# Reordering VectorE's and ScalarE's work ahead of the MLP in a streaming encoder layer

## The chip, the cores and the metric

The kernel runs on eight cores of one Trainium2 chip, with the same program on each. A core has TensorE (PE, matrix products), VectorE (DVE), ScalarE (ACT), GpSimd (POOL) and SyncE (SP, which issues most transfers); each runs its own instructions in program order, and they wait for one another by semaphores. TensorE writes into eight PSUM banks. The metric is the device time in microseconds of the slowest core.

## The reference

One layer of a streaming encoder, on four new streams of 4096 frames (16 learned meta tokens ahead of each) and on eight running streams of 64 frames:

```
z = rmsnorm(x) @ w_in;  xr, gate, glu_v, glu_g = split(z)          # 4 x 512 columns
xc = causal_conv4(xr);  r, i = sigmoid(heads(xc))                   # RG-LRU branch
a  = exp(-8 r softplus(-lambda));  h_t = a_t h_(t-1) + sqrt(1 - a_t^2) i_t xc_t
y_rnn  = h * gelu(gate)
v  = glu_v * sigmoid(glu_g);  y_conv = silu(layernorm(causal_conv31(v)))
x += [rmsnorm(y_rnn), rmsnorm(y_conv)] @ w_out
x += relu(rmsnorm(x) @ w_up)^2 @ w_down;   y = rmsnorm(x)
```

The states of the two convolutions and of h are outputs too.

## The kernel before

Each core has half of one new stream (2048 frames) and one running stream (64 frames). Where its half is the second, the state h at its start comes from a prefix of 2064 frames, for which only the RG-LRU branch up to h is computed. Features lie on the 128 partitions, frames along the row. The prefix goes in five tiles of up to 416 frames (q or r = 0 to 4), the main part in five of 400 or 428 (i or c = 0 to 4; recurrence r = 5 to 9).

There are two parts. Ahead of the MLP, a main tile is normed (`square_h`, `stat_h`, `rstd_h`, `norm_h`) and projected: `glu_h` with `glu_tanh` and `glu`, `gate_h` with `gelu`, `xr_h`. `turn` and `turn_copy` rearrange the GLU's output for the depthwise convolution, which runs in two blocks S = 0, 1 over 16 groups g (`dwconv`, `dw_evac`, `vc_cast`) with layer-norm statistics (`ln_tiles`); `build_wph` builds its 16 weight groups on VectorE. Prefix tile q goes through `square_p`, `stat_p`, `rstd_p` and `xr_p`. Recurrence tile r goes through `conv4`, `conv_bias`, `conv_cast`, `gates`, `gate_tanh`, `gate_u`, `exp_a`, `square_a`, `sqrt_m`, `gate_b` and `scan` (the last on VectorE); the loop over main tiles i = 0 to 2 carries recurrence tile r = i + 2 with it. xr and the gelu gate are spilled to DRAM (`spill`) and loaded again in the MLP part (`load_xr`, `load_gg`). Weights of the projections come as f32 in eight pieces (`load_wb`) and are multiplied by the norm's gain, four by ScalarE and four by VectorE (`fold_wb`), before the first `glu_h`. GpSimd issues the prefix loads (`load_xp`) and casts w_up and w_down to bf16 in DRAM, paced by TensorE's progress.

The MLP part then goes over the five main tiles: 32 up tiles, 8 down tiles, with the output projection of the next tile inside. The second convolution block's layer norm, silu and norm end in the first MLP tile; `spill_y(1)` writes its result, over whose buffer `square_x1(0)` then writes the squares that `stat_m(0)` sums.

The order is written out by hand for each engine. PSUM tiles ahead of the MLP take banks 0 to 5 in rotation, in the order of a list `tiles`, which names for each what frees it; a tile's matmuls wait for whoever read the tile six places back. Banks 6 and 7 sum the layer-norm statistics. SP's queue takes the loads and spills in program order, each with its waits, so that an instruction behind a waiting one waits too.

The lines that matter: TensorE L388 (`stat`), L405 (`stat_h(4)`), L410 (projections), L428 (`glu_h`'s first product), L467 (`dwconv`), L477 (`turn`), L497 (`ln_tiles`), L655 (down); ScalarE L684 (`fold_wb`), L703 (`square_h4`), L715 (`square_h`), L733 (`conv_bias`), L783 (`gelu`), L869 (`square_x1`); VectorE L1070 (`fold_wb`), L1087 (`square_p`), L1132 (`build_wph`), L1219 (`glu`), L1231 (`norm_h`), L1239 (`vc_cast`), L1282 (`y_conv`); SP L1587 (`spill_y`), L1630 (`load_wd`).

Of the kernel before, what the change touches and what calls it, by code (L numbers as in the profile page):

```python
# [103 lines left out]
def build_program():  # L104
# [24 lines left out]
    with contextlib.ExitStack() as es:  # L129
# [189 lines left out]
        for i in range(3):  # L319
            r = i + EARLY  # L320
            tiles += t_conv4(r)
            if i == 0:
                tiles += t_statH(0) + t_statP(3) + t_xrP(3)
            tiles += t_glu(i) + t_gates(r) + t_gate(i) + t_turn(i) + t_statH(i + 1)
            if i == 0:
                tiles += t_statP(4) + t_xrP(4)
            tiles += t_xrH(i)
        tiles += t_conv4(5) + t_dw(0, range(0, 4)) + t_glu(3) + t_gates(5) + t_dw(0, range(4, 8)) + t_gate(3) + t_turn(3) + t_dw(0, range(8, 12))
        tiles += t_statH(4) + t_xrH(3) + t_dw(0, range(12, 16))
# [45 lines left out]
        def _(e):  # L375
# [125 lines left out]
            def rms_c0(bs):  # L501
                n = SUP[0][1]
                e.wait_ge(a_mean, 1)
                for b in bs:
# [60 lines left out]
            for i in range(3):  # L565
                r = i + EARLY
                conv4(r)
                if i == 0:
                    stat_h(0)
                    stat_p(3)  # L570
                    xr_p(3)
# [4 lines left out]
                gates(r)  # L576
                gate_h(i)
                turn(i)
                stat_h(i + 1)
                if i == 0:  # L580
                    stat_p(4)
                    xr_p(4)
                xr_h(i)
            conv4(5)
            dwconv(0, range(0, 4))
            ln_tiles(0, [0, 1])
            glu_h(3)
            gates(5)
            ln_tiles(0, [2, 3])
            dwconv(0, range(4, 8))  # L590
            ln_tiles(0, [4, 5])
            gate_h(3)
            turn(3)
            ln_tiles(0, [6, 7])
            dwconv(0, range(8, 12))
            stat_h(4)
            ln_tiles(0, [8, 9])
            xr_h(3)
            ln_tiles(0, [10, 11])
# [7 lines left out]
            rms_c0([0, 1])  # L607
            turn(4)
            rms_c0([2, 3])
# [59 lines left out]
        def _(e):  # L669
# [235 lines left out]
            for r in range(EARLY):  # L905
# [14 lines left out]
                for j in range(4):  # L920
                    conv_bias(r + 1, j)
                fold_wb(r)
# [4 lines left out]
            tables(SET_LN)  # L927
            square_h(0)
            rstd_h(0)
            rstd_p(3)  # L930
            for i in range(3):
# [7 lines left out]
                for j in range(4):  # L939
                    gate_tanh(r, j)  # L940
                for j in range(4):
                    gelu(i, j)
                for k in range(2):
                    turn_copy(i, k)
                square_h(i + 1)
                tables(SET_LN)
                rstd_h(i + 1)
                if i == 0:
                    rstd_p(4)
                for j in range(4):  # L950
                    exp_a(r, j)
# [12 lines left out]
            for j in range(4):  # L964
                gelu(3, j)
            turn_copy(3, 0)
            turn_copy(3, 1)
            for g in range(8, 12):
                dw_evac(0, g)
            tables(SET_LN)  # L970
            for j in range(4):
                exp_a(5, j)
# [3 lines left out]
            for g in range(12, 14):  # L976
                dw_evac(0, g)
            sqrt_m(5)
            for g in range(14, 16):
# [4 lines left out]
            glu_tanh(4, 1)  # L984
            rstd_c(0)
            tables(SET_SILU)
            glu_tanh(4, 2)
            for g in range(0, 4):
                silu(0, g)
            glu_tanh(4, 3)  # L990
            square_yc0(0)
            for b in range(1, 4):
# [4 lines left out]
            for j in range(4):  # L997
                gelu(4, j)
            turn_copy(4, 0)
            turn_copy(4, 1)  # L1000
            square_yr(0)
            rstd_k(0)
# [64 lines left out]
        def _(e):  # L1067
# [284 lines left out]
            for r in range(EARLY):  # L1352
# [12 lines left out]
                if r == 1:  # L1365
                    fold_wb(2)
                    fold_wb(6)
            square_p(3)
            norm_h(0)
            fold_wb(3)  # L1370
            fold_wb(7)
            xr_p(3)
            for i in range(3):
                r = i + EARLY
                if i > 0:
                    for j in range(4):
                        conv_cast(r, j)
                    tail_x(r)
                for j in range(4):
                    glu(i, j)  # L1380
                gate_u(r)
                turn_copy(i, 2)
                turn_copy(i, 3)
                if i == 0:
                    square_p(4)
                    xr_p(4)
                xr_h(i)
                norm_h(i + 1)
                for h in range(2):
# [448 lines left out]
```

## Time and profile before

| | us |
|---|---|
| three runs: lowest, median, highest | 979.0, 984.75, 989.31 |
| the profiled execution | 981.9 |
| its slowest core, first to last instruction | 980.4 |
| all cores in it | 962.8 to 980.4 |

The profile is of the slowest core. A line of a wait names the engine and line that waited, who released it, the total, how often, and the longest.

### The profile page before, as it was taken

To read this page: it belongs to the slowest core of one execution; us is meant where nothing else is said; L and a number is where in the kernel's file an instruction comes from. 1 tells how busy PE (TensorE), PEld (TensorE's weight loads), DVE (VectorE), ACT (ScalarE), POOL (GpSimd) and SP (SyncE) were. 2 spreads that over 40 slices of the span, in tenths; PEclk is the share of its full clock that TensorE was granted. 3 is DMA by queue.
4 is the path that set the end of the run, shared out by engine and by line. 5 is a ranking of instruction groups with operands and counts; after the bars stand their busy time and mean duration, and the time that the engine had idled before them with its cause. 6 is when DMAs were issued, how large, how long until landed. Compare 5 with 4: busy or idle time off the path is not lost.

```text
span 980.4 us, 13720 instructions; the slowest of 8 cores (962.8 to 980.4 us)
## 1 busy us (share of the span) xinstructions
PE 840.6 (86%) x4580; PEld 453.5 (46%) x4580; DVE 479.6 (49%) x764; ACT 430.4 (44%) x670; POOL 63.0 (6%) x67
## 2 busy tenths in 40 slices
PE   1965986867696957899699999999999999999995
PEld 0432443434363436455355555555555554555552
DVE  6468257474523564657432565136742457224213
ACT  2685534535254675486332553137330572323201
POOL 0000000000000000012000120001200111001100
PEclk9977988989797987999799999999999999999998
DMA  8887457838453586967935587346944478356151
GB/s 238 171 212 148 61 105 185 122 86 114 125 73 102 116 178 140 243 212 173 243 126 180 175 239 263 129 137 197 265 176 172 155 203 258 145 186 200 46 200 72
DMA packets 64418, 161.03 MB, mean 164 GB/s; under 512 B 15968, under 2 KB 49248, under 8 KB 52064
## 3 DMA queue, kind: packets, MB, share of 16 engines
q1 hardware_dynamic: 56688, 137.66, 45.8%
q0 software_dynamic: 7664, 22.51, 15.7%
q8 instruction: 39, 0.64, 0.3%
q14 instruction: 27, 0.22, 0.1%
HBM read 161.00 MB, written 34.25 MB: 199 GB/s over the span
## 4 chain that ended last, share of the span: by engine, by line
PE 66%; DVE 11%; ACT 7%; DMA 6%; issue 5%; SPq 3%; DVEq 0%; ACTq 0%; POOLq 0%
PE ps L655 21%; PE ps L636 17%; PE ps L410 10%; PE ps L532 5%; PE ps L388 3%; DMA xall<-xT 3%; PE ps L467 2%; DVE ti L1148 2%; DMA r<-w_in_a 2%; DMA yc_spill<-xall 1%; PE ps L447 1%; DVE r L1132 1%; PE ps L428 1%; ACT xall L715 1%; DVE hn L1231 1%
## 5 line engine op out<-in xcount | busy, mean ns | idle before, releaser
L655 PE MATMUL ps<-r 128*128 128x428 bf16 (+1 forms) x1280 | 233.9, 342 | 6.0 <-DVE r L1463 6.0
L636 PE MATMUL ps<-hn,r 128*128 128x428 bf16 (+1 forms) x1280 | 235.4, 343 | 2.6 <-ACT hn L863 2.5
L655 PEld LDWEIGHTS ps<-r 128*128 128x128 bf16 x1280 | 124.2, 97 | 113.0 <-issue 8.8
L636 PEld LDWEIGHTS ps<-hn,r 128*128 128x128 bf16 x1280 | 125.0, 98 | 108.1 <-issue 6.0
L1027 ACT ACTIVATE r<-ps 128x428 f32<-128x428 f32 (+1 forms) x160 | 81.8, 521 | 126.5 <-PE ps L636 107.9
L1463 DVE TENSOR_TENSOR r<-ps,r 128x428 bf16<-128x428 f32 (+1 forms) x120 | 70.8, 596 | 100.1 <-ACT r L1027 100.0
L410 PE MATMUL ps<-hn,r 128*128 128x428 bf16 (+2 forms) x480 | 96.9, 358 | 18.0 <-DVE r L1219 15.3
L1559 POOL TENSOR_TENSOR r<-r 128x428 bf16<-128x428 f32 (+1 forms) x40 | 48.6, 1215 | 483.4 <-ACT r L1027 483.4
L410 PEld LDWEIGHTS ps<-hn,r 128*128 128x128 bf16 x480 | 48.3, 102 | 62.6 <-issue 27.6
L388 PE MATMUL ps<-xall,onesM 128*128 128x428 bf16 (+3 forms) x112 | 33.8, 466 | 47.4 <-DVE xall L1078 18.5
L1312 DVE TENSOR_TENSOR ps<-ps,rsH 128x428 f32<-128x428 f32 (+1 forms) x24 | 14.6, 607 | 93.7 <-PE ps L655 93.7
L532 PE MATMUL ps<-r 128*128 128x428 bf16 (+1 forms) x320 | 58.2, 341 | 1.6 <-DVE r L1191 1.6
L863 ACT ACTIVATE hn<-xall,cvec_s 128x428 bf16<-128x428 f32 (+1 forms) x40 | 25.7, 646 | 57.9 <-DVE xall L1304 57.7
L674 ACT ACT_TABLE_LOAD x39 | 50.0, 1283 | 1.7 <-PEq L105 1.1
L1148 DVE TENSOR_TENSOR_SCAN ti<-ta,hcar,ti 128x416 f32<-128x416 f32 (+5 forms) x44 | 45.1, 1061 | 1.7
L532 PEld LDWEIGHTS ps<-r 128*128 128x128 bf16 x320 | 31.0, 97 | 28.1 <-issue 2.0
L388 PEld LDWEIGHTS ps<-xall,onesM 128*128 128x128 bf16 x112 | 12.8, 121 | 64.6 <-issue 60.6
L467 PE MATMUL ps<-r 128*128 128x314 bf16 (+1 forms) x288 | 39.1, 292 | 2.9 <-ACT xc L733 2.9
L1312 DVE TENSOR_TENSOR ps<-ps,m_t 128x428 f32<-128x428 f32 x16 | 10.0, 624 | 57.1 <-PE ps L655 57.1
L428 PE MATMUL ps<-hn,r 128*128 128x428 bf16 (+1 forms) x160 | 34.3, 355 | 4.1 <-ACT xc L733 2.8
L410 PE MATMUL ps<-xall,r 128*128 128x416 bf16 (+1 forms) x160 | 34.2, 379 | 3.0 <-DVE r L1347 3.0
L1304 DVE TENSOR_TENSOR xall<-ps,xall 128x428 f32<-128x428 f32 (+1 forms) x40 | 23.6, 596 | 25.7 <-PE ps L532 25.3
(136 smaller groups left out, 872.2 us busy)
## 6 DMA issues: line engine op xcount, KB each, us to landing
r<-wdn_b SPq DMA_DIRECT2D x40, 1024.0 KB, 6.0
r<-wup_b SPq DMA_DIRECT2D x36, 1024.0 KB, 6.3
xall<-xT SPq DMA_DIRECT2D x8, 1712.0 KB, 15.4
wdn_b<-w_dn POOLq DMA_DIRECT2D x8, 1024.0 KB, 11.1
r<-w_in_b SPq DMA_DIRECT2D x8, 768.0 KB, 25.6
yT<-xall SPq DMA_DIRECT2D x3, 1712.0 KB, 12.8
wup_b<-w_up POOLq DMA_DIRECT2D x4, 1024.0 KB, 13.1
r<-w_up POOLq DMA_DIRECT2D x4, 1024.0 KB, 16.5
```

The costliest lines, as they stand in the source:

```text
L388: ins = e.matmul(b[:, :n], lhsT=ones[:], rhs=buf[:, k, :n], start=(i == 0), stop=(i == len(ks) - 1))
L410: ins = e.matmul(b[:, :n], lhsT=w[:, k, j * 128:(j + 1) * 128], rhs=buf[:, k, o:o + n], start=(k == 0), stop=(k == 7))
L428: ins = e.matmul(b[:, :n], lhsT=w_g[:, k, j * 128:(j + 1) * 128], rhs=hn[:, k, :n], start=(k == 0), stop=(k == 7))
L467: ins = e.matmul(b[:, :n], lhsT=Wph[:, g * SHIFTS + d, :], rhs=VP[:, g, HC + o - d:HC + o - d + n], start=(d == 0), stop=(d == SHIFTS - 1))
L532: ins = e.matmul(b[:, :n], lhsT=w_out[:, k, m * 128:(m + 1) * 128], rhs=mix[:, k, :n], start=(i == 0), stop=(i == 7))
L636: ins = e.matmul(b[:, :n], lhsT=wu[U % 4][:, k, mi * 128:(mi + 1) * 128], rhs=hn[:, k, :n], start=(k == 0), stop=(k == 7))
L655: ins = e.matmul(b[:, :n], lhsT=wd[(U + 2) % 3][:, k, :], rhs=hT[:, k, :n], start=(k == 0), stop=(k == 31))
L674: e.preload_act_table_set(name)
L1027: e.activation(out=t_relu[F % 3][:, :n], in_=bank_of("up", F)[:, :n], func=AF.Relu).then_inc(a_relu, 1)
L1148: e.tensor_tensor_scan(out=ti[:, j, o:o + n], data0=ta[:, j, o:o + n], data1=ti[:, j, o:o + n], initial=init, op0=ALU.mult, op1=ALU.add).t ...
L1463: e.tensor_tensor(out=hT[:, f, :n], in0=bank_of("up", F)[:, :n], in1=t_relu[F % 3][:, :n], op=ALU.mult).then_inc(v_h2, 1)
L1559: e.tensor_tensor(out=hT[:, f, :n], in0=t_relu[F % 3][:, :n], in1=t_relu[F % 3][:, :n], op=ALU.mult).then_inc(g_h2, 1)
```

## The change

The order changes, not the work. In the diff, in order: the list of PSUM tiles; TensorE; ScalarE; VectorE; SP.

- Prefix tile 3's `stat_p` and `xr_p` go from ahead of `glu_h(0)` to behind `gates(2)` and behind `turn(0)`; tile 4's go behind `xr_h(0)`.
- `square_h(0)`, `rstd_h(0)` go ahead of ScalarE's last two folds, `norm_h(0)` ahead of VectorE's four; SP waits for prefix tile 2 before it issues the last four pieces of weights.
- ScalarE: `square_h(i + 1)` goes ahead of the gelus (but for i = 1), `exp_a` ahead of `rstd_h`.
- VectorE: `square_a` goes earlier; `gate_b` and `scan` of a tile go into the next tile, in two halves around the first `glu`; `build_wph` comes one group at a time.
- `ln_tiles` come in fours, `xr_h(3)` ahead of `stat_h(4)`; the order of layer norm, `glu(4)`, silu and the following steps is changed on both engines, and `y_conv(0)` alternates with `vc_cast(1)`.
- SP: `load_xh(2)`, `load_xh(3)` later, `load_xr(0)` earlier; `spill_y(1)` ahead of the loads of two w_down pieces.

```diff
--- before.py
+++ after.py
@@ -320,13 +320,18 @@
     if i == 0:
-        tiles += t_statH(0) + t_statP(3) + t_xrP(3)
-    tiles += t_glu(i) + t_gates(r) + t_gate(i) + t_turn(i) + t_statH(i + 1)
+        tiles += t_statH(0)
+    tiles += t_glu(i) + t_gates(r)
+    if i == 0:
+        tiles += t_statP(3)
+    tiles += t_gate(i) + t_turn(i)
+    if i == 0:
+        tiles += t_xrP(3)
+    tiles += t_statH(i + 1) + t_xrH(i)
     if i == 0:
         tiles += t_statP(4) + t_xrP(4)
-    tiles += t_xrH(i)
 tiles += t_conv4(5) + t_dw(0, range(0, 4)) + t_glu(3) + t_gates(5) + t_dw(0, range(4, 8)) + t_gate(3) + t_turn(3) + t_dw(0, range(8, 12))
-tiles += t_statH(4) + t_xrH(3) + t_dw(0, range(12, 16))
+tiles += t_xrH(3) + t_statH(4) + t_dw(0, range(12, 16))
 tiles += t_glu(4) + t_xrH(4) + t_gate(4) + t_turn(4)
@@ -498,10 +503,10 @@
 
-    def rms_c0(bs):
+    def rms_c0():
         n = SUP[0][1]
         e.wait_ge(a_mean, 1)
-        for b in bs:
+        for b in range(4):
             e.wait_ge(a_syc, b + 1)
@@ -567,36 +572,35 @@
             stat_h(0)
-            stat_p(3)
-            xr_p(3)
             e.wait_ge(a_wb, 4)
...
         gates(r)
+        if i == 0:
+            stat_p(3)
         gate_h(i)
         turn(i)
+        if i == 0:
+            xr_p(3)
         stat_h(i + 1)
+        xr_h(i)
         if i == 0:
...
             xr_p(4)
-        xr_h(i)
     conv4(5)
     dwconv(0, range(0, 4))
-    ln_tiles(0, [0, 1])
     glu_h(3)
+    ln_tiles(0, range(0, 4))
     gates(5)
-    ln_tiles(0, [2, 3])
     dwconv(0, range(4, 8))
-    ln_tiles(0, [4, 5])
     gate_h(3)
+    ln_tiles(0, range(4, 8))
     turn(3)
-    ln_tiles(0, [6, 7])
     dwconv(0, range(8, 12))
+    xr_h(3)
+    ln_tiles(0, range(8, 12))
     stat_h(4)
-    ln_tiles(0, [8, 9])
-    xr_h(3)
-    ln_tiles(0, [10, 11])
     dwconv(0, range(12, 16))
@@ -604,9 +608,8 @@
     gate_h(4)
-    rms_c0([0, 1])
+    rms_c0()
     turn(4)
-    rms_c0([2, 3])
     for g in range(16):
@@ -919,15 +922,15 @@
             conv_bias(r + 1, j)
+        if r == 1:
+            tables(SET_LN)
+            square_h(0)
+            rstd_h(0)
         fold_wb(r)
...
             e.activation(out=taps, in_=taps, func=AF.Copy, scale=0.5).then_inc(a_taps, 1)
-    tables(SET_LN)
-    square_h(0)
-    rstd_h(0)
-    rstd_p(3)
     for i in range(3):
@@ -938,17 +941,23 @@
             gate_tanh(r, j)
+        if i != 1:
+            square_h(i + 1)
         for j in range(4):
             gelu(i, j)
-        for k in range(2):
-            turn_copy(i, k)
-        square_h(i + 1)
+        if i == 0:
+            tables(SET_LN)
+            rstd_p(3)
+        turn_copy(i, 0)
+        turn_copy(i, 1)
+        if i == 1:
+            square_h(i + 1)
         tables(SET_LN)
+        for j in range(4):
+            exp_a(r, j)
         rstd_h(i + 1)
...
             rstd_p(4)
-        for j in range(4):
-            exp_a(r, j)
         sqrt_m(r)
@@ -963,43 +972,37 @@
         gelu(3, j)
+    tables(SET_LN)
     turn_copy(3, 0)
     turn_copy(3, 1)
+    for j in range(4):
+        exp_a(5, j)
     for g in range(8, 12):
         dw_evac(0, g)
-    tables(SET_LN)
-    for j in range(4):
-        exp_a(5, j)
     square_h4(0)
...
     rstd_h(4)
-    for g in range(12, 14):
-        dw_evac(0, g)
     sqrt_m(5)
-    for g in range(14, 16):
+    for g in range(12, 16):
         dw_evac(0, g)
...
     mean_copy(0)
-    glu_tanh(4, 1)
     rstd_c(0)
     tables(SET_SILU)
-    glu_tanh(4, 2)
-    for g in range(0, 4):
-        silu(0, g)
-    glu_tanh(4, 3)
-    square_yc0(0)
-    for b in range(1, 4):
+    for b in range(4):
+        if b < 3:
+            glu_tanh(4, b + 1)
         for g in range(4 * b, 4 * b + 4):
...
         gelu(4, j)
+    rstd_k(0)
     turn_copy(4, 0)
...
     square_yr(0)
-    rstd_k(0)
     for g in range(16):
@@ -1362,83 +1365,84 @@
         scan(r, 2)
-        if r == 1:
-            fold_wb(2)
-            fold_wb(6)
+    norm_h(0)
+    for i in (2, 6, 3, 7):
+        fold_wb(i)
     square_p(3)
-    norm_h(0)
-    fold_wb(3)
-    fold_wb(7)
-    xr_p(3)
     for i in range(3):
...
         if i > 0:
+            gate_b(r - 1, 0)
+            scan(r - 1, 0)
             for j in range(4):
...
             tail_x(r)
-        for j in range(4):
+        glu(i, 0)
+        if i > 0:
+            gate_b(r - 1, 1)
+            scan(r - 1, 2)
+        for j in range(1, 4):
             glu(i, j)
+            build_wph(4 * i + j - 1, 4 * i + j)
         gate_u(r)
+        build_wph(4 * i + 3, 4 * i + 4)
         turn_copy(i, 2)
         turn_copy(i, 3)
+        square_a(r, 0)
+        square_a(r, 1)
         if i == 0:
+            xr_p(3)
             square_p(4)
-            xr_p(4)
         xr_h(i)
         norm_h(i + 1)
-        for h in range(2):
-            square_a(r, h)
-        for h in range(2):
-            gate_b(r, h)
-            scan(r, 2 * h)
-        build_wph(6 * i, min(6 * i + 6, 16))
+        if i == 0:
+            xr_p(4)
+    gate_b(4, 0)
+    scan(4, 0)
     for j in range(4):
...
     tail_x(5)
-    for g in range(0, 4):
-        vc_cast(0, g)
+    vc_cast(0, 0)
+    vc_cast(0, 1)
+    gate_b(4, 1)
+    scan(4, 2)
+    vc_cast(0, 2)
+    vc_cast(0, 3)
     for j in range(4):
         glu(3, j)
-    gate_u(5)
     for g in range(4, 8):
         vc_cast(0, g)
+    build_wph(12, 16)
+    gate_u(5)
     turn_copy(3, 2)
     turn_copy(3, 3)
+    square_a(5, 0)
+    square_a(5, 1)
     for g in range(8, 12):
         vc_cast(0, g)
-    square_a(5, 0)
-    square_a(5, 1)
     xr_h(3)
     norm_h(4)
-    for g in range(12, 14):
-        vc_cast(0, g)
     gate_b(5, 0)
-    for g in range(14, 16):
+    gate_b(5, 1)
+    for g in range(12, 16):
         vc_cast(0, g)
     glu(4, 0)
-    gate_b(5, 1)
-    glu(4, 1)
     ln_var(0)
-    ln_sub(0, 0)
-    glu(4, 2)
-    ln_norm(0, 0)
-    glu(4, 3)
-    ln_sub(0, 1)
-    ln_norm(0, 1)
+    for b in range(4):
+        ln_sub(0, b)
+        ln_norm(0, b)
+        if b < 3:
+            glu(4, b + 1)
     xr_h(4)
-    ln_sub(0, 2)
-    ln_norm(0, 2)
-    ln_sub(0, 3)
-    ln_norm(0, 3)
     scan(5, 0)
     scan(5, 2)
+    y_rnn(0)
     turn_copy(4, 2)
     turn_copy(4, 3)
-    y_rnn(0)
     for b in range(4):
         y_conv(0, b)
-    for g in range(16):
-        vc_cast(1, g)
+        for g in range(4 * b, 4 * b + 4):
+            vc_cast(1, g)
     mix_r(0)
@@ -1647,6 +1651,7 @@
     load_xh(0)
+    e.wait_ge(d_xp[0], 16)
     for i in (2, 6, 3, 7):
@@ -1655,24 +1660,24 @@
             load_xh(1)
-            e.wait_ge(p_xrp, 4 * NP)
-            e.wait_ge(v_sqp, NP)
-            load_xh(2)
-        if i == 1:
-            e.wait_ge(v_hn, 8)
-            load_xh(3)
-        if i == 2:
-            load_xr(0)
         if i == 3:
...
         spill(gg_d, gg, i, d_sgg)
+        if i == 1:
+            load_xr(0)
         if i == 3:
...
         spill(xr_d, xrs, i, d_sxr)
+        if i == 0:
+            e.wait_ge(p_xrp, 4 * NP)
+            e.wait_ge(v_sqp, NP)
+            load_xh(2)
+            e.wait_ge(v_hn, 8)
+            load_xh(3)
     e.wait_ge(v_hn, 4 * NM)
@@ -1700,11 +1705,10 @@
             if g == 4 and c == 0:
+                spill_y(1)
                 e.wait_ge(d_sgg, 16 * NM)
-                e.wait_ge(v_yc, 32)
                 load_wd(1)
                 load_wd(2)
-                spill_y(1)
             if g == 4 and c > 0:
```

## Rows read from the trace of the kernel before

**Rows 1.** The page's first line: the profiled span.
```profile
span 980.4 us, 13720 instructions; the slowest of 8 cores (962.8 to 980.4 us)
```
**Rows 2.** Stretches: length, busy us (count) of PE, PEld, DVE, ACT, POOL; clock, DMA, GB/s.
```profile
60.00:400.00 340.00, 257.49 (x1395) 141.84 (x1396) 182.65 (x296) 175.36 (x278) 10.83 (x19) 0.87 0.62 122
400.00:980.00 580.00, 552.49 (x3059) 297.70 (x3057) 261.06 (x396) 223.18 (x349) 48.62 (x40) 0.98 0.59 184
335.00:365.00 30.00, 19.94 (x117) 11.39 (x114) 19.38 (x30) 20.54 (x30) 1.09 (x2) 0.89 1.00 185
```
**Rows 3.** TensorE's waits, 0 to 400 us: total us, times, longest.
```profile
PE ps L497 <- DVE r L1239: 18.6, 2, 9.4
...
PE ps L410 <- DVE r L1219: 15.3, 2, 7.7
PE ps L388 <- ACT xall L715: 14.6, 4, 8.2
PE ps L405 <- ACT xcb L703: 8.4, 2, 6.6
PE ps L477 <- ACT r L783: 7.9, 1, 7.9
PE ps L388 <- DVE xall L1087: 7.5, 3, 3.1
...
PE ps L467 <- ACT xc L733: 2.9, 1, 2.9
PE ps L428 <- ACT xc L733: 2.8, 2, 1.4
```
**Rows 4.** Timeline, main tile 1: start, us, engine, line, [idle before, releaser].
```profile
144.65 1.61 PE L410 MATMUL ps<-hn,r 128*128 128x428 bf16 x8
...
153.10 7.70 DVE L1132 TENSOR_TENSOR r<-r 128x1152 bf16<-128x1152 f32 x6
...
162.74 3.01 PE L410 MATMUL ps<-hn,r 128*128 128x428 bf16 x8 [7.70 <-DVE r L1219]
```
**Rows 5.** Timeline, 59 to 97 us, up to the first main tile.
```profile
59.41 1.89 DVE L1087 TENSOR_TENSOR xall<-xall 128x3328 bf16<-128x3328 bf16 x1 [2.00 <-DMA xall<-xT]
...
75.02 3.03 ACT L684 ACTIVATE r<-r,cvec_s 128x1536 bf16<-128x1536 f32 x2
...
80.27 3.53 DVE L1070 TENSOR_SCALAR r<-r,cvec_s 128x1536 bf16<-128x1536 f32 x2
...
82.58 3.04 PE L388 MATMUL ps<-xall,onesM 128*128 128x432 bf16 x8 [8.17 <-ACT xall L715]
...
87.54 3.96 DVE L1231 TENSOR_TENSOR hn<-xall,rsH 128x864 bf16<-128x864 f32 x4
...
90.60 6.12 PE L410 MATMUL ps<-xall,r 128*128 128x416 bf16 x32
```
**Rows 6.** Timeline, VectorE ahead of the first `vc_cast`.
```profile
251.33 5.16 DVE L1132 TENSOR_TENSOR r<-r 128x1152 bf16<-128x1152 f32 x4
```
**Rows 7.** Timeline, VectorE's `y_conv` of the first block.
```profile
366.71 7.39 DVE L1282 SCALAR_TENSOR_TENSOR xall<-xall,cvec_s,mean_t 128x314 bf16<-128x314 f32 x16 [4.20 <-ACT mean_t L680]
```
**Rows 8.** Timeline, SP's queue in the first MLP tile.
```profile
446.43 0.80 SPq L1630 DMA_DIRECT2D r<-wdn_b  x2
447.34 13.04 SPq L1587 DMA_DIRECT2D yc_spill<-xall  x4
```
**Rows 9.** Timeline, ScalarE and TensorE behind the second y spill.
```profile
472.80 2.87 ACT L869 ACTIVATE xall<-xall 128x3200 bf16<-128x3200 f32 x1 [7.78 <-DMA yc_spill<-xall]
...
475.92 2.83 PE L388 MATMUL ps<-xall,onesM 128*128 128x400 bf16 x8 [6.58 <-ACT xall L869]
```
**Rows 10.** Stretches again: five microseconds of the second y spill.
```profile
455.00:460.00 5.00, 5.00 (x31) 2.91 (x30) 1.78 (x3) 4.51 (x6) 0.56 (x1) 1.00 1.04 129
```
**Rows 11.** Transfers issued from 370 to 382 us: KB each, median us to landing.
```profile
yc_spill<-xall SPq DMA_DIRECT2D x4, 314.0 KB, 7.3
```
**Rows 12.** The page's transfers: KB each, median us to landing.
```profile
xall<-xT SPq DMA_DIRECT2D x8, 1712.0 KB, 15.4
```

## The prediction

> **What bounds the kernel now.** I read the span and then busy time by stretch. The stretch from 400 us on is TensorE's: 552 of 580 us busy at a granted clock of 0.98. The stretch from 60 to 400 us is nobody's: TensorE 257 of 340 us, VectorE 183, ScalarE 175, DMA share 0.62 [rows 1, 2]. So 82.5 us of TensorE's idleness lie there, ahead of the MLP, and the reordering is about those. Next I read who TensorE waited for in that stretch: nearly every long wait names VectorE or ScalarE [rows 3], while each of these engines is half idle. They are late because of their order, not their load. Idleness also costs afterwards: the granted clock of the stretch is 0.87, and a tile of eight matmuls that takes 1.61 us in a busy stretch takes 3.01 behind a wait of 7.70 us [rows 2, 4], about the lower of the two clock levels (1.2 instead of 2.4 GHz). I price each long wait that goes with a further 1.4 us, the difference of these two rows.
>
> The sum is made against the profiled execution: span 980.4 us [rows 1], 981.9 us with what lies around it, 2.85 below the median of 984.75.
>
> **Start to the end of tile 0 (about 143 us): nothing.** Gains first. VectorE waited 2.00 us for prefix tile 2; SP now holds the last four weight pieces (3 MB) until that tile is in, so it should land before VectorE is free for it: 2.0 earlier. ScalarE runs `square_h(0)` ahead of its two folds: 3.03 earlier. Together `stat_h(0)` starts about 5.1 before its old 82.58, at 77.5; it takes 3.04, `rstd_h` about 1.3, `norm_h(0)` 3.96, which ends at 85.9. Then the loss: all four of VectorE's folds, 2 x 3.53 = 7.06, now stand behind `norm_h(0)`, and `glu_h(0)` waits for all of them: 93.0. It started at 90.60 + 6.12 = 96.7, but with the statistics and projection of prefix tile 3 done [rows 5]. These are owed now: 6.12 + about 1.45 = 7.6, less at full clock, say 7.2; and TensorE, idle for 12 us before 93.0, starts slowly, 1.4. Net -4.9. In tile 0 it is repaid: `square_h(1)` goes ahead of the gelus, and `xr_p(3)` and `xr_h(0)` fill the time around `stat_h(1)`, so that a quarter of the 14.6 (2.15: 14.6 less the first 8.17, over three) and one of the `square_p` waits (2.2 of the 7.5) go [rows 3, 5], with some 2.5 of slow clock. One new wait: `rstd_p(3)` now stands behind gelu and a table load, and with six banks in rotation the second tile of `turn(0)` needs its bank; ScalarE frees it some 1.8 after TensorE comes there. Sum -4.9 + 2.15 + 2.2 + 2.5 - 1.8 = +0.2, taken as 0. The bounds are -5 (clock and fill not regained) and +5 (folds overlap better).
>
> **Tiles 1 and 2: 18.4.** The wait of 7.70 at 162.74 is as long as the six `build_wph` (7.70) ahead of the first `glu` [rows 4]; its twin in tile 2 makes 15.3 [rows 3]. Now one `build_wph` follows each `glu`, and half of the previous tile's `gate_b` and `scan` come after the first `glu`. Two builds (2.6) and that half stand before the last `glu`, while TensorE fills six more tiles of 1.45: I leave 2.5 of the 15.3. So 12.8, two cold tiles 2.8, and the 2.8 that waited for `conv_bias` behind `sqrt_m` [rows 3], since `square_a` now comes earlier.
>
> **`stat_h(3)`: 3.2.** The last 2.15 of the 14.6 goes [rows 3], and a slow half of the tile, about 1.0. In tile 1 the square stays behind the copies, so that wait stays.
>
> **First depthwise block: 14.9.** 9.2 of the 18.6 came of four builds (5.16 [rows 6]) and two scans ahead of `vc_cast`; now the layer-norm tiles come behind the whole of `glu_h(3)`, which covers the casts. Also 2.9 for the bank behind `conv_bias` [rows 3], and two cold groups, 2.8.
>
> **`stat_h(4)`: 5.0.** `exp_a(5)` leaves ScalarE's path to `square_h4`, and `xr_h(3)` fills in. Of 8.4, 1.9 stay (the halves of the square), and 3.0 come new: `vc_cast(0,12)` now stands behind `norm_h(4)` and both `gate_b(5)`. 3.5 + 1.5 of clock.
>
> **Layer norm: 9.4.** The 7.9 [rows 3] waited for gelu behind the whole silu run. Now each `glu_tanh` comes between silu batches fed at once, and `scan(5)` is behind; 1.0 stays. 6.9 + 2.5 of slow clock.
>
> **Second block: 8.8.** 9.4 of the 18.6 is `vc_cast(1,0)` behind sixteen `y_conv` (7.39 [rows 3, 7]). Interleaved by four, the first cast comes 1.9 after `mean_t`, and `rstd_k(0)` no longer waits for `square_yr`. I leave 2 for the last gate spill (below): 7.4 + 1.4.
>
> **The spill: 9.0.** `square_x1(0)` waited 7.78 for the second y spill, TensorE 6.58 behind it. In the SP queue the spill stood behind two 1 MB loads of w_down and took 13.04 us to issue [rows 8, 9]. Ahead of them it starts at 446.4. Its own time is not shown alone. The lower bound is its 0.89 MB at the 129 GB/s seen while it ran (6.9 us [rows 10]), the upper one what it took, to 472.7. The larger first spill, issued with no load ahead, landed 7.3 after each issue [rows 11]; I take this, so about 459, before ScalarE is free at 465.0 (472.80 - 7.78). Then the whole 6.58 goes, with 1.4 for the cold `stat_m` and 1.0 for the next tile. The two loads are issued some 4 later and have until 471 and 477; at 6.0 to land they are hidden; past that each us costs one. The Trainium skill, DMA: Bandwidth & Descriptors, section Specifications, says that transfers under 512 B are done as read-modify-write and miss line rate; here a run is 222 bf16, 444 B, against 628 B in the first spill. By that rule the spill is slow wherever it stands, and the sum would be 922 instead of 913.
>
> **At nothing:** `load_xh(2)` and `load_xh(3)` go behind the first spill. They are issued about 6 later; 15.4 to land [rows 12] leaves several us before `square_h(2)` wants the data. SP waits there with only spills queued behind it. Uncovered, each us costs one, up to 6. `load_xr(0)` moves up, off the path.
>
> Sum: 0 + 18.4 + 3.2 + 14.9 + 5.0 + 9.4 + 8.8 + 9.0 = 68.7, and 981.9 - 68.7 = 913.2.
>
> **Rivals.**
> A. The spill is slow by itself. For it: 129 GB/s at a DMA share of 1.04 [rows 10]; against: that rate is still 7 us. It lands at 472 as before, the 9.0 go: 922.
> B. Transfers take the place of the waits. From 335 to 365 us the DMA engines were full (share 1.00) with w_out and w_up [rows 2]. The last gate spill, for which `dw_evac(1,6)` waits, now comes some 16 us after w_out instead of 25, inside this burst; and the first y spill moves next to the casts of the last w_up pieces. About 10 us at each of the two places beyond the 2 allowed: 931 to 933. Against: the stretch's mean share is only 0.62.
> C. Not faster. The stretch becomes transfer-bound: 0.62 x 340 = 211 us of full DMA must fit into 340 - 60 = 280. From 1.33 times this time it would lengthen the stage; if contention makes it 1.6 times (340 us) nothing is gained, beyond that it is slower: at 1.7 times, 359 us, about 1000. Against: the engines stand idle in many slices, and the MLP moves 184 GB/s against 122 here [rows 2].
> D. The waits only move: VectorE, in its new order, is the one that is late at the next bank, and the idleness reappears: within 1% of 982. Against: VectorE is busy for 183 of 340 us.
>
> **Chances.** Forecast 0.62 (its own range 896 to 921), A 0.11, B 0.17, C 0.05, D 0.05. The predicted time is 913. The low end is 889: the start gains its 5, the leftovers of 2.5, 3.0 and 2 vanish, and the clock gives back some 10 more. The high end reaches over A and B to 939; beyond it lie C, D and half of the worst of B. About 1% (10 us) is what a measurement here can tell from no change. Faster by that 0.90, within it 0.05, slower 0.05.
>
> **What would show it.** The stretch from `stat_h(0)` to the first up tile about 60 us shorter with TensorE's idle time down from 82 to some 30 and a clock above 0.93; a wait of about 12 us ahead of `glu_h(0)` for VectorE's folds; none of 7.7 in tiles 1 and 2; a wait of about 2 in `turn(0)` for `rstd_p(3)`; y spill landed by about 13 us after its first issue and no wait of `stat_m(0)`. It is wrong if the gate spill or w_up loads show up as releasers (B), or if TensorE waits for `glu` at the gates tiles of tiles 1 and 2 by more than 3 us each (D).

## The result and the profile after

The changed kernel takes 921.7 us (median of 4 runs, 918.5 to 932.3), against 981.9 for the kernel before beside it: ratio 0.937, 95% interval [0.929, 0.945]. Forecast: 913.0, range 889 to 939. Executions that count as slow, the one of 932.3 us here among them, are left out of every ratio, so that `ln_order_back` and `yconv_block` below have one time each (940.0 and 923.2 us) and no ratio. Measured again with the last experiments it took 930.7 us, ratio 0.949 [0.944, 0.953]; one source of the scatter is shown below. The profiled execution took 920.29 us, so the working's 68.7 us stand against 981.9 - 920.3 = 61.6.

The page's first line, which answers to [rows 1], and stretches of the changed kernel on its slowest core (columns as in [rows 2]): the stage ahead of the MLP as a whole, from `glu_h(1)` to `conv4(6)`, from there to `outproj(1)`, and 120 us of the main tiles.

```profile
span 918.8 us, 13719 instructions; the slowest of 8 cores (910.0 to 918.8 us)
```

```profile
60.00:345.00 285.00, 246.78 (x1443) 140.91 (x1442) 188.68 (x304) 177.60 (x280) 10.83 (x19) 0.95 0.78 141
...
142.71:326.16 183.45, 167.00 (x1026) 98.96 (x1024) 121.31 (x220) 124.87 (x208) 6.76 (x12) 0.99 0.83 148
326.16:426.40 100.24, 88.05 (x491) 48.59 (x490) 61.91 (x93) 55.35 (x94) 11.74 (x10) 0.95 0.99 234
...
140.00:260.00 120.00, 114.41 (x657) 63.36 (x654) 79.92 (x129) 76.97 (x122) 4.14 (x8) 1.00 0.96 164
```

The last three between the same marks in the kernel before:

```profile
142.29:389.78 247.49, 183.15 (x1026) 103.88 (x1025) 132.82 (x229) 127.27 (x212) 6.76 (x12) 0.88 0.63 127
389.78:491.00 101.22, 86.74 (x491) 48.41 (x489) 61.91 (x93) 55.12 (x94) 11.75 (x10) 0.93 0.82 214
...
140.00:260.00 120.00, 83.63 (x409) 41.84 (x408) 78.55 (x114) 55.00 (x83) 3.62 (x7) 0.87 0.72 140
```

Nearly the whole gain lies between `glu_h(1)` and `conv4(6)`: 247.5 us became 183.5 for the same 1026 matmuls. TensorE's idle time there fell from 64.3 to 16.5 us, and the matmuls themselves take 167.0 instead of 183.2 us, at a granted clock of 0.99 instead of 0.88. The next stretch gained 1.0 us only, and its DMA share rose to 0.99. Ahead of both, `glu_h(1)` starts 0.4 us later; behind `outproj(1)` 3.0 us were lost.

TensorE's waits, 0 to 345 us, of the changed kernel; they answer to [rows 3] (lines have moved: L393 was L388, L502 was L497, L415 was L410, L433 was L428, L482 was L477; L512 is `rms_c0`, which sums for the norm behind the layer norm, and waits for the squares that ScalarE writes in L834).

```profile
PE ps L433 <- DVE r L1073: 12.8, 1, 12.8
PE ps L393 <- ACT xall L718: 7.4, 2, 5.2
...
PE ps L512 <- ACT r L834: 3.8, 2, 2.8
PE ps L502 <- DVE r L1242: 3.8, 3, 2.9
...
PE ps L482 <- ACT rsP L681: 1.9, 1, 1.9
```

The two waits of 7.7 us in the main tiles, the 7.9 behind gelu and the two 9 us waits for `vc_cast` are gone; 12.8 us for VectorE's folds ahead of `glu_h(0)` are new. Then SP, ScalarE and TensorE in the first MLP tile (timeline of the changed kernel; [rows 8, 9] of before), and the landing of the second y spill's four parts (KB each, median us from issue):

```profile
372.34 13.49 SPq L1627 DMA_DIRECT2D r<-wup_b  x3
...
378.14 4.17 PE L639 MATMUL ps<-hn,r 128*128 128x400 bf16 x16 [2.06 <-DMA r<-wup_b]
...
385.93 7.50 SPq L1591 DMA_DIRECT2D yc_spill<-xall  x4
...
408.60 2.87 ACT L872 ACTIVATE xall<-xall 128x3200 bf16<-128x3200 f32 x1 [3.93 <-DMA yc_spill<-xall]
...
411.72 2.83 PE L393 MATMUL ps<-xall,onesM 128*128 128x400 bf16 x8 [2.73 <-ACT xall L872]
```

```profile
yc_spill<-xall SPq DMA_DIRECT2D x4, 222.0 KB, 14.2
```

The spill is in front of the two w_down loads, yet it is issued 59.8 us behind `conv4(6)` (57.6 before), still takes 22.7 us until ScalarE may go on (25.5 before), and a w_up piece is late in front of it.

### The profile page after: what moved, and what is told of

Read it like the earlier page. It is cut to its first block, busy times and chain, and to the rows that moved or that the text cites. A ratio compares the mean times of both kernels' runs of the same rounds, so it can differ in the third digit from the quotient of the medians.

```text
span 918.8 us, 13719 instructions; the slowest of 8 cores (910.0 to 918.8 us)
## 1 busy us (share of the span) xinstructions
PE 823.8 (90%) x4580; PEld 448.3 (49%) x4580; DVE 478.6 (52%) x764; ACT 431.2 (47%) x670; POOL 63.0 (7%) x67
## 4 chain that ended last, share of the span: by engine, by line
PE 70%; DMA 11%; DVE 8%; ACT 5%; issue 4%; SPq 1%; DVEq 0%; ACTq 0%
PE ps L658 23%; PE ps L639 19%; PE ps L415 11%; PE ps L537 5%; DMA wup_b<-r 3%; PE ps L393 3%; DVE ti L1151 3%; PE ps L433 2%; DMA r<-wup_b 2%; PE ps L452 2%; DMA yc_spill<-xall 2%; DMA r<-w_in_a 2%; PE ps L472 2%; DMA gg_spill<-r 1%; PE ps L482 1%
## 5 line engine op out<-in xcount | busy, mean ns | idle before, releaser
L1030 ACT ACTIVATE r<-ps 128x428 f32<-128x428 f32 (+1 forms) x160 | 81.9, 521 | 129.7 <-PE ps L639 111.1
L415 PE MATMUL ps<-hn,r 128*128 128x428 bf16 (+2 forms) x480 | 92.1, 346 | 1.5 <-DVE r L1205 1.3
L415 PEld LDWEIGHTS ps<-hn,r 128*128 128x128 bf16 x480 | 47.2, 99 | 41.7 <-issue 3.8
L393 PE MATMUL ps<-xall,onesM 128*128 128x428 bf16 (+3 forms) x112 | 28.3, 406 | 29.5 <-DVE xall L1081 17.9
L433 PE MATMUL ps<-hn,r 128*128 128x428 bf16 (+1 forms) x160 | 34.0, 355 | 13.5 <-DVE r L1073 12.8
L1307 DVE TENSOR_TENSOR xall<-ps,xall 128x428 f32<-128x428 f32 (+1 forms) x40 | 23.6, 596 | 25.7 <-PE ps L537 25.3
L472 PE MATMUL ps<-r 128*128 128x314 bf16 (+1 forms) x288 | 35.8, 277 | 1.2 <-DVE r L1189 0.9
L415 PE MATMUL ps<-xall,r 128*128 128x416 bf16 (+1 forms) x160 | 33.5, 375 | 2.7 <-DVE r L1350 2.7
L393 PEld LDWEIGHTS ps<-xall,onesM 128*128 128x128 bf16 x112 | 11.8, 109 | 42.6 <-issue 36.6
## 6 DMA issues: line engine op xcount, KB each, us to landing
r<-w_up POOLq DMA_DIRECT2D x4, 1024.0 KB, 17.6
```

The source lines that it names most:

```text
L393: ins = e.matmul(b[:, :n], lhsT=ones[:], rhs=buf[:, k, :n], start=(i == 0), stop=(i == len(ks) - 1))
L415: ins = e.matmul(b[:, :n], lhsT=w[:, k, j * 128:(j + 1) * 128], rhs=buf[:, k, o:o + n], start=(k == 0), stop=(k == 7))
L433: ins = e.matmul(b[:, :n], lhsT=w_g[:, k, j * 128:(j + 1) * 128], rhs=hn[:, k, :n], start=(k == 0), stop=(k == 7))
L472: ins = e.matmul(b[:, :n], lhsT=Wph[:, g * SHIFTS + d, :], rhs=VP[:, g, HC + o - d:HC + o - d + n], start=(d == 0), stop=(d == SHIFTS - 1))
L1030: e.activation(out=t_relu[F % 3][:, :n], in_=bank_of("up", F)[:, :n], func=AF.Relu).then_inc(a_relu, 1)
```

## The experiments

Whole times scatter by up to 15 us, so most verdicts rest on marks in TensorE's timelines, as means over the eight cores of one profile for each kernel: the starts of `glu_h(1)`, of the first and second depthwise blocks (dw0, dw1), of `conv4(6)` and of `outproj(1)`. The first column of `long_runs`, `keeps_first`, `scans_back`, `ln_order_back` and `after_again` (the changed kernel once more) holds, on one to three cores, a stall that is told at the end of this section.

| us, mean of 8 cores | glu_h(1) to dw0 | dw0 to dw1 | dw1 to conv4(6) | conv4(6) to outproj(1) |
|---|---|---|---|---|
| before | 96.2 | 122.4 | 28.3 | 98.9 |
| changed | 70.9 | 97.3 | 17.7 | 96.4 |
| spill_back | 70.3 | 96.3 | 17.9 | 105.0 |
| long_runs | 73.2 | 97.0 | 17.4 | 93.4 |
| keeps_first | 72.6 | 97.5 | 18.9 | 95.3 |
| folds_first | 70.7 | 97.4 | 18.5 | 101.2 |
| builds_six | 81.9 | 102.7 | 17.4 | 99.6 |
| scans_back | 71.7 | 96.9 | 18.1 | 98.6 |
| tiles_back | 83.2 | 101.9 | 18.0 | 98.9 |
| ln_order_back | 74.8 | 100.8 | 17.6 | 98.8 |
| yconv_block | 70.5 | 96.5 | 22.8 | 96.6 |
| after_again | 75.9 | 97.5 | 17.3 | 96.5 |
| rows_casts | 70.5 | 96.5 | 18.7 | 94.9 |
| rows_casts_folds | 70.7 | 96.7 | 18.1 | 93.8 |

**The spill's place.**
```diff
-    spill_y(1)
     e.wait_ge(d_sgg, 16 * NM)
+    e.wait_ge(v_yc, 32)
     load_wd(1)
     load_wd(2)
+    spill_y(1)
```


> The changed kernel with one part undone: the second y spill stands behind the two w_down loads again. The forecast had put 9.0 us on this move. My theory now: the spill's place hardly matters, because SP reaches it only when the three w_up loads ahead of it have been issued (385.93 us in the changed kernel, 59.8 us after conv4(6), against 57.6 before the change). Put back, it is issued about 2.8 us later (the two loads' 2.77 us of issue), so TensorE's idle time ahead of stat_m(0) goes from 2.73 us to 4 to 6 us, and the time from conv4(6) to outproj(1) from about 100 to 102 to 103 us; whole time 922 to 926 us. The forecast's step, if it was right in size: conv4(6) to outproj(1) 9 us longer, about 931 us. If the transfers are bound by their sum of bytes, no change, within 1 us.

Ratio 0.956 [0.953, 0.959]. The stretch to `outproj(1)` is 105.0 us, 8.6 more than in the changed kernel and 6.1 more than before the change. Timeline, core 2:
```profile
385.93 1.14 SPq L1634 DMA_DIRECT2D r<-wdn_b  x2
387.18 12.67 SPq L1591 DMA_DIRECT2D yc_spill<-xall  x4
...
417.70 2.87 ACT L872 ACTIVATE xall<-xall 128x3200 bf16<-128x3200 f32 x1 [12.88 <-DMA yc_spill<-xall]
```
My expectation missed, the forecast's size was right: the move is worth its 9 us. Most of it was used up, as with the spill in its old place the same stretch had become 6 us longer. What made it longer no run isolates: that the stage ahead is shorter is one reading, but `tiles_back`, whose stage ahead is 17 us longer than the changed kernel's, has a stretch of 98.9 us, not a shorter one.

**The spill's runs.** (In this kernel the last two MLP tiles read other columns of y.)
```diff
+    yz_d = dram("yz_spill", [4, 32, 16 * (OCOLS - 314)], BF16)
...
     for q in range(4):
+        if S == 1:
+            e.dma_start(out=yz_d[q], in_=ysf[32 * q:32 * q + 32, 0:16 * n]).then_inc(d_syc, 16)
+            continue
```


> The changed kernel with the second y spill written to a tensor of its own in one run of 7104 B for each partition, in place of 16 runs of 444 B; the same bytes at the same place of the queue. (The loads of y for the last two MLP tiles then read columns of the first y spill: same shapes, other values.) Rival A (the spill is slow by itself because of its short runs): its last part lands 5 to 8 us after its issue in place of 19.8, the 2.73 us ahead of stat_m(0) go, conv4(6) to outproj(1) is 3 us or more shorter; 916 to 918 us. My theory (it waits among the other transfers of the queue): its last part still lands 14 to 20 us after its issue, the idle time ahead of stat_m(0) stays over 1.5 us; 920 to 922 us.

Issue and landing on core 2, the same bytes at the same place of the queue:
```profile
383.33 2.30 SPq L1593 DMA_DIRECT2D yz_spill<-xall  x4
```
```profile
yz_spill<-xall SPq DMA_DIRECT2D x4, 222.0 KB, 7.4
```
On the eight cores the median part landed 7.3 to 13.3 us after its issue, against 11.4 to 18.1 in the changed kernel, and the four took SP 2.1 to 2.6 us to issue instead of 5.3 to 9.4. `stat_m(0)` waits on no core, and the stretch is 93.4 us, 3.0 less. Rival A's mechanism holds: its short runs are a large part of what made this spill slow. The Trainium skill, DMA: Bandwidth & Descriptors, section Specifications, has transfers below 512 B done as read-modify-write; the runs agree for these stores in their times, 444 B against 7104 B, though a trace does not show the read itself. The whole time, 0.945 [0.941, 0.950], does not show it, as VectorE of two cores of this profile waited 11.5 us in the stall below.

**The kept w_up pieces ahead of the first y spill.**
```diff
-    spill_y(0)
     keep_wu(0)
     keep_wu(1)
+    spill_y(0)
```


> The changed kernel, and keep_wu(0) and keep_wu(1) ahead of the first y spill on SP, into the stretch at 315 to 325 us in which the DMA engines were nearly idle (busy share 0.01 to 0.12). My theory (the first y spill and the kept w_up pieces run into the last two w_up casts, and this makes all later loads late): the wait for load_wu(4) (2.06 us, with a cold tile of 4.17 us in place of 2.9) is gone, the w_up loads and with them the second y spill are issued 4 to 8 us earlier, and the 2.73 us ahead of stat_m(0) go too; conv4(6) to outproj(1) becomes 94 to 97 us, whole time 914 to 918 us. Rival A (the second spill is slow by itself because of its 444 B runs): it still takes over 20 us to land, only the 2 to 3 us of load_wu(4) go, 918 us or more. Rival C (the stretch is bound by its bytes): no change, 921 us.

95.3 us, 1.1 less, while dw1 to `conv4(6)` grew by 1.2: on core 1 (22.0 us there) ScalarE now waits 6.0 us for the last gate spill, and `stat_m(0)` still waits on four cores, up to 4.8 us. The stretch came out as expected, the whole time did not: nothing won; 0.946 [0.941, 0.951]. So the order of these transfers alone is not what makes the stretch long.

**The folds.**
```diff
+    for i in (2, 6):
+        fold_wb(i)
     norm_h(0)
-    for i in (2, 6, 3, 7):
+    for i in (3, 7):
         fold_wb(i)
```


> The changed kernel, and VectorE's folds 2 and 6 ahead of norm_h(0), where VectorE waits 3.83 us for rstd_h(0). My theory (TensorE's longest wait left, 12.8 us ahead of glu_h(0), is for VectorE's folds alone, and the prefix tile 3 now stands behind them): glu_h(0) starts 3 to 3.5 us earlier (at about 89 us in place of 92.1), and most of it stays to the end: whole time 917 to 919 us. Rival (the gain goes into the next wait of tile 0, for rstd_p(3) or for VectorE's builds): glu_h(0) earlier, glu_h(1) not, whole time 921 us. Rival (the folds wait for their transfers): norm_h(0) is held up and the time grows by 1 to 3 us.

`glu_h(0)` started at 88.1 us instead of 90.2 (means), and the gain reached `conv4(6)`; then the stretch to `outproj(1)` was 101.2 us, worst on cores 0 and 1 (106.9, 106.7), where TensorE waited up to 4.4 us for w_up loads and 4.4 and 4.9 us for the y spill. 0.948 [0.944, 0.952]. Whether being earlier or chance did that, this run can't tell.

**The parts ahead of the MLP, undone.** Builds in sixes (`builds_six`), scans at the end of their tile (`scans_back`), both (`tiles_back`), the layer norm's order (`ln_order_back`), `y_conv(0)` in one block (`yconv_block`); the first and the last as diffs:
```diff
     for j in range(1, 4):
         glu(i, j)
-        build_wph(4 * i + j - 1, 4 * i + j)
     gate_u(r)
-    build_wph(4 * i + 3, 4 * i + 4)
...
         xr_p(4)
+    build_wph(6 * i, min(6 * i + 6, 16))
...
-build_wph(12, 16)
```
```diff
     y_conv(0, b)
-    for g in range(4 * b, 4 * b + 4):
-        vc_cast(1, g)
+for g in range(16):
+    vc_cast(1, g)
```


> The changed kernel with one part undone: VectorE's builds of Wph stand in blocks of six at the end of each main tile again (6, 6 and 4), the scans stay where the change put them. Read on all eight cores from the start of glu_h(1) to the first depthwise product (mean 96.2 us before, 70.9 after) and from there to the second block of depthwise products (122.4 and 97.3). My theory: half or more of the first stretch's gain is the builds, since six of them (7.7 us) stood ahead of the next tile's casts; the first stretch becomes 78 to 84 us, and the second, rid of the four builds in it, 93 to 97 us. Rival (the scans carry it, the builds fit into gaps anyway): first stretch 71 to 74 us.

> The changed kernel with one part undone: VectorE's gate_b and scan stand at the end of their own main tile again, behind norm_h, the builds stay spread. The same two stretches (96.2 and 122.4 us before, 70.9 and 97.3 after, means of eight cores). My theory: two products and four scans (6.2 us) stand again ahead of the next tile's casts, the first stretch becomes 76 to 82 us, the second 98 to 103 us (tile 2's scans come ahead of vc_cast(0,0)). Rival (the builds carry it): first stretch 71 to 74 us, second unchanged.

> The changed kernel with two parts undone at once: the builds of Wph in blocks of six and VectorE's gate_b and scan at the end of their own tile, as before the change. Undone alone, the builds cost 11.0 us from glu_h(1) to the first depthwise product (70.9 to 81.9 us) and the scans 0.8 us. If each covers the other (builds and scans share one gap ahead of the next tile's casts), both together cost 18 to 26 us in that stretch, 89 to 97 us, as the forecast's 18.4 + 3.2 us for it would have it. Rival (the scans' place is worth nothing at all): 82 to 84 us as with the builds alone.

> The changed kernel with one part undone: the order around glu(4) and the first layer norm on VectorE, ScalarE and TensorE as it was before (ScalarE's tanh of glu(4) ahead of the row of the norm, the turn's copies ahead of rstd_k(0), rms_c0 in two parts). Read: first depthwise product to the second block of them (122.4 us before, 97.3 after). Forecast's step: 9.4 us of this stretch; so 105 to 108 us here. Rival (the layer norm was hidden by other work, the stretch's gain is the builds and the scans): 97 to 100 us.

> The changed kernel with one part undone: y_conv(0) as one block ahead of all vc_cast(1) on VectorE. Read: second block of depthwise products to conv4(6) (28.3 us before on all cores, 17.1 to 18.5 after, mean 17.7). Forecast's step: 8.8 us; so 25 to 28 us here, and the whole time 7 to 10 us longer. Rival (the last gate spill then sets the pace of the block, so that nothing is saved or lost): 18 to 20 us.

TensorE's waits, 140 to 345 us, one fence each for `builds_six` (core 4), `tiles_back`, `ln_order_back` and `yconv_block` (core 0):
```profile
PE ps L415 <- DVE r L1222: 7.3, 3, 3.6
PE ps L460 <- DVE r L1222: 4.0, 3, 2.3
```
```profile
PE ps L415 <- DVE r L1222: 14.1, 3, 7.0
```
```profile
PE ps L482 <- ACT r L787: 7.9, 1, 7.9
```
```profile
PE ps L502 <- DVE r L1242: 6.8, 2, 3.9
```
The builds cost 11.0 + 5.4 us (whole 0.965 [0.958, 0.971]), the scans alone nothing (0.8 us, all of it the stall on one core; 0.942 [0.936, 0.948]), both together 12.3 + 4.6 (0.959 [0.957, 0.962]). The places of the builds are the largest part that a run has undone, that of the scans hardly counts. With the old layer norm the wait of 7.9 us for gelu is back to the tenth, but the stretch grows by 3.5 us only (4.1 on the cores without the stall), since the 3.8 us of `rms_c0` that the new order leaves go with it. The block of `y_conv` costs 5.1 us of the forecast's 8.8. Of the expectations, that for the first stretch of `builds_six` held, while its second was put 6 us too low; for `scans_back` and `tiles_back` the rivals held; the last two lie between theory and rival.

Together these parts are 12.3 + 4.6 + 3.5 + 5.1 = 25.5 of the 61.0 us that the eight cores gained on average from `glu_h(1)` to `conv4(6)`, if they add up. What the other moves are worth (ScalarE's order, `square_a` earlier, the prefix tiles' places, `ln_tiles` in fours) no run took apart.

**The changed kernel again, and two versions meant to beat it.** The first version has two edits that no run separates: the second spill in long runs, its data read back from there in 16 or 32 small loads (4 or 8 before); and two of GpSimd's casts moved (the diff shows these only). The second has the folds as above too.
```diff
     e.wait_ge(d_x[0], 32)
+    cast_weights(1)
...
-    if i < 3:
+    if i in (0, 3):
         e.wait_ge(p_xrh, 4 * i + 4)
         cast_weights(1)
```


> The changed kernel itself, once more, beside the two versions below. 921 to 930 us; in some executions a core should show the stall found in other runs: VectorE's xr_h(2) waiting 11 to 21 us for the spill of xr of tile 1, at about 210 us.

> The changed kernel with two edits. First, the second y spill goes in runs of 7104 B to a tensor of its own, and the loads of y for the last two MLP tiles read it from there (sixteen or thirty-two small loads in place of four or eight), so nothing is left out. Second, GpSimd's two w_down casts behind p_xrh of tiles 1 and 2 move, one ahead of tile 0 and one to p_xrh of tile 3, where the DMA engines were free (busy share 0.09 to 0.27 at 90 to 110 us, 0.22 at 260 to 270 us). My theory (short runs make the spill slow, and the spill of xr stalls because the casts fill the queues in tiles 1 and 2): no wait of stat_m(0) on any core, conv4(6) to outproj(1) 92 to 95 us on average, no core with a stall at 200 to 235 us, whole time 908 to 914 us with less scatter. Rival (the stretches are bound by their bytes): whole time within 3 us of the changed kernel's on this chip. Rival (the many small loads hold up SP in the later MLP tiles): the rest behind outproj(1) grows by 3 us or more.

> The version above and, as a third edit, VectorE's folds 2 and 6 ahead of norm_h(0). Alone this edit brought glu_h(0) from 90.2 to 88.1 us on average, but the later transfers took it back. My theory: with the transfers eased it stays, whole time 2 to 3 us below the version above, 905 to 912 us. Rival (w_up's loads come no sooner): the same time as the version above.

930.7 us (0.949 [0.944, 0.953]) for the changed kernel, 920.2 (0.939 [0.937, 0.941]) and 915.1 (0.933 [0.930, 0.936]) for the two. The last is the fastest here, 15.6 us below the changed kernel on the same chip; the expectations had 914 and 912 at most, 6 and 3 us too low. A part of what is missing is a new wait. TensorE's waits from 425 us on, core 6 of the first version and core 1 of the second, the slowest of each profile:
```profile
PE ps L659 <- DMA r<-wdn_b: 4.1, 1, 4.1
```
```profile
PE ps L659 <- DMA r<-wdn_b: 3.3, 1, 3.3
```
The 32 small loads hold SP for 19.0 to 22.1 us, where the changed kernel's 8 take 11.7 to 16.7, and the w_down loads stand behind them in its queue. From `outproj(1)` to TensorE's end these two cores took 485.2 and 484.7 us, all sixteen of the changed kernel's two profiles 479.6 to 480.2: the expectation's second rival, on the core that sets the time.

One source of the 930.7 is seen in its profile (932.5 us): core 6, VectorE and TensorE in main tile 2 (timeline), and transfers issued from 150 to 235 us:
```profile
219.28 2.83 PE L452 MATMUL ps<-xrb,Dr 128*128 128x400 bf16 x8 [9.77 <-DMA xrb<-xr_spill]
...
228.50 2.13 DVE L1205 CAST r<-ps 128x428 bf16<-128x428 f32 x4 [22.21 <-DMA xr_spill<-r]
...
229.25 2.79 PE L452 MATMUL ps<-xrb,Dr 128*128 128x400 bf16 x8 [7.15 <-DVE r L1205]
```
```profile
q0 software_dynamic: 864, 6.29, 62.8%
q1 hardware_dynamic: 4134, 5.54, 28.6%
...
xr_spill<-r SPq DMA_DIRECT2D x2, 428.0 KB, 29.5
```
`xr_h(2)` may write its buffer only when the spill of tile 1 is out, and that spill, issued at 175.8 us, landed 52.6 us later. On the other cores of this profile it took 16.2 to 43.5 us, in the first profile of the changed kernel 15.1 to 18.2, before the change 11.0 to 17.3, and with the two casts moved 6.2 to 11.2 on all sixteen cores of the two profiles. VectorE's wait, of 7.0 to 23.2 us, stood on 9 of 72 cores of the nine profiles with the casts in their place and the builds spread, and on none of those sixteen. On the nine the spill took 41.8 to 53.6 us, on the other 63 at most 29.7; what singles the nine out is open. The second y spill comes 200 us later, so the shorter landing is the casts' doing. Their stretch of 140 to 260 us (core 0, with the folds early) has this share of DMA, against 0.96 above:
```profile
140.00:260.00 120.00, 113.32 (x642) 62.35 (x641) 77.15 (x126) 75.91 (x119) 3.62 (x7) 0.99 0.75 142
```

## Why the prediction was right, and where it was not

- **The bound, the chance of faster, the range:** right. The engines were late by their order; both measured times lie in 889 to 939.
- **Start to the end of tile 0, 0:** 0.4 us lost on the slowest cores (2.6 as a mean), within the bounds of 5. `glu_h(0)` was put at 93.0 and came at 92.1, its wait at 12 and was 12.8, the new one for `rstd_p(3)` at 1.8 and was 1.9.
- **Tiles 1 and 2 with `stat_h(3)`, 21.6:** 27.4 (mean 25.3). Idle time fell by 24.3 - 4.4 = 19.9 us, 17.8 were put; the clock gave 7.5 instead of 3.8. The cause named, the builds ahead of the next tile's first steps, is shown by `builds_six` for 11.0 of the 25.3; the scans' part is refuted.
- **First depthwise block, `stat_h(4)`, layer norm, 14.9 + 5.0 + 9.4 = 29.3:** 26.7 (mean 25.1). The two leftovers were right: 1.9, and 2.9 for `vc_cast(0,12)` where 3.0 was put. The layer norm was priced too high: 3.8 us stay at `rms_c0` where 1.0 was left.
- **Second block, 8.8:** 9.9 (mean 10.6), of which the undone `y_conv` explains 5.1; the rest was not taken apart.
- **Together to `conv4(6)`, 59.7:** 63.6. Of it idle time 47.9 (47.7 were put) and clock 16.2 (12.0 were put), less the 0.4 at the start. Most of the clock's surplus is in tiles 1 and 2: the working counts one slow tile behind each wait of 7.7 us, but in the kernel before the 32 matmuls of `xr_h(1)`, behind a wait of 2.15 us for `square_h`, took 7.04 us too, against 5.95 for those of `gate_h(1)`. That the idle time is met to 0.2 us is luck: its three parts were 19.9, 19.5 and 8.5, and 17.8, 22.5 and 7.4 were put.
- **The spill, 9.0:** the step that failed. The working took over the 7.3 us in which the larger first spill landed after each issue. The second landed 14.2 after each issue (median of its parts), of 444 B runs and in a stretch with the DMA engines full, and 1.0 us was gained (mean 2.5). The move's price was right (8.6 undone), but the queue it was priced in was that of before, and the stretch in the old queue order had become 6 us longer, for a cause that stays open. In long runs the spill landed after 7.4 on the same core, so the run length is what the 7.3 left out; it is worth 3.0 us of the stretch. Rival A (0.11) has this mechanism; that its price of 922 is what was measured is luck, as the stage ahead gained 3.9 more than the sum has and 3.0 were lost at the end. Of rival B, the w_up load that is late is seen, while for the last gate spill ScalarE waits 3.5 us on the slowest core and TensorE under 1.
- **Behind `outproj(1)`, 0:** 3.0 lost. TensorE's busy time there is the same (474.34 and 474.32 us); the time from its end to the core's last instruction grew from 9.7 to 12.7, and goes with the neighbour (last section): the slowest core now ends with core 3, before it ended 13 us behind core 5. This was no step of the forecast.
- **"`load_xr(0)` moves up, off the path", and 0.62 as an argument against transfers:** true of the slowest core of the first profile, but not of every execution: 0.72 had become 0.96 in the main tiles, and on a core in eight VectorE waited 7 to 23 us there; on three of these nine TensorE waited 8.7 to 10.0 us for `load_xr(0)` itself. On core 5 of the first profile ScalarE waited 7.3 us for x of tile 4 (dw0 to dw1 100.5 us, 97.1 on most others).
- **The signs:** The stage from 60 us on has 38.2 us of TensorE's idle time (82.5 before, some 30 were put) at a clock of 0.95 (above 0.93). The waits of 12.8 and 1.9 us came, those of 7.7 went. But the spill landed 22.7 us after its first issue, not by 13, `stat_m(0)` waits 2.73 us, and a w_up load, named as a sign of B, released TensorE once (2.06).

63.6 + 1.0 - 3.0 = 61.6, against 68.7.

## What to carry to other kernels

When a stage of idle engines gets shorter, its transfers don't: divide the bytes of each stretch by its new length before pricing anything that waits for a landing, and look at which casts are released by the progress of the work. A store of short runs next to weight loads is worth a layout of its own, if reading it back does not take many small loads ahead of others. Removed idle time returned another third of itself here as clock (16.2 on 47.9 us), so price the clock over the whole stretch, not only behind the long waits.

## What the runs showed of the hardware that was not expected

- A transfer of 428 KB on SP's queue, the spill of xr of tile 1, took 6.2 to 11.2 us with two of GpSimd's casts moved away, and 15.1 to 53.6 us in the nine profiles with them in place and the builds spread. Around the one of 52.6 us the casts' queue had 62.8% of the DMA engines' time with 864 packets (7.3 KB each), SP's 28.6% with 4134 (1.3 KB each); whether the size of the packets decides the shares, no run shows.
- The drain, from TensorE's end to the core's last instruction, goes with the neighbour. Where TensorE of cores 2k and 2k + 1 ends within 0.5 us of each other, counted from each core's own start, it is 12.4 to 13.5 us on all sixteen such cores of the fourteen profiles (906.0 and 905.9 in the changed kernel: 12.7 and 12.6). Where they end 10 us or more apart it is 9.6 to 9.8 (899.0 and 913.3 when measured again: 9.7 and 9.7), on 18 of 20 cores; the two others, 10.3 and 10.7, ended 25 us or more ahead of their neighbours. In the first MLP tile a late core often had a late neighbour (106.9 and 106.7 in `folds_first`), but not always (106.1 and 96.9 in `spill_back`). The Trainium skill, HBM Reference, section Specifications (TRN2), says that the two cores of a pair share the bandwidth of their memory; the drains agree, though no run here took a neighbour away.
